# One decoder layer on eight cores: split only keys and values, the other products on raw float32 weights in column tiles

### What is the reference?

```python
hn = rms_norm(h, g)
q, k, v, fg, glu_in, gate_attn, gate_conv = split(hn @ w_in)     # 1024 each, fg 16, glu_in 2048
s = q @ k.T / 8 + cum_t - cum_s          # cum = cumsum(log_sigmoid(fg)), per head, causal
a = (softmax(s) @ v) @ w_attn_out
u = glu_in[:, :1024] * sigmoid(glu_in[:, 1024:])
c = depthwise_causal_conv(u, 31 taps) + b
c = silu(layer_norm(c)) @ w_conv_out + b_out
h = h + (sigmoid(gate_attn) * a + sigmoid(gate_conv) * c) @ w_out
h = h + square(relu(rms_norm(h) @ w_up)) @ w_down                 # width 4096
y = rms_norm(h)
```

### What was edited?

Only key and value weights are still split, with two buffers for each part. The queries, the gated unit, both gates and the two branch projections take the raw float32 piece, in two column tiles of 64 (the halo of the gated unit and the 16 last value rows in four strips of 32). Keys, queries, probabilities and values of the attention are float32 too. The ring has 25 rooms, and 12 more once the last split piece is used. The order is new: values first, then all queries, the whole gated unit, and the eight stages, in which `FILL` places the three units that are left and stage 3 the second half of the values. The probabilities are scaled by ScalarE instead of VectorE. The sum over features of the layer norm is begun on VectorE. GpSimd and VectorE go through the taps up to a step count per stage.

```diff
-RAW = 15
-HI = 6
+FILL = {1: "ga", 5: "gc", 6: "co"}
+CONV_STEP_AT = {0: 3, 1: 8, 2: 11, 3: 21}
+SPLIT_BUFS = 2
+RING = 25
+HN_ROOMS, SPLIT_ROOMS = 8, 2 * SPLIT_BUFS
...
@@ gpsimd
             select_heads(0)
-            for s in range(SPLIT_PIECES):
-                for p in range(1, PAIRS):
-                    if s == PIECE_AT[FILLERS[p - 1], 0]:
-                        select_heads(p)
...
-                for piece_, steps in ((PIECE_AT[FILLERS[2], 0], range(CONV_FIRST)),
-                                      (PIECE_AT[("k", 5), 0], range(CONV_FIRST, POOL_STEPS))):
-                    if s == piece_:
-                        pool.wait_ge(taps_halved, 1)
-                        for i in steps:
-                            multiply_taps(i)
+            select_heads(1)
+            pool.wait_ge(taps_halved, 1)
+            pool.wait_ge(u_ready, 2)
+            done = 0
+            for p in range(2, PAIRS):
+                end = CONV_STEP_AT.get(p - 1, POOL_STEPS)
+                for i in range(done, end):
+                    multiply_taps(i)
+                done = end
+                select_heads(p)
@@ scalar
+            def scale_probs(p):
+                act.wait_ge(inverted, p + 1)
+                A(probs[:, :], probs[:, :], ACT.Copy, scale=rinv[:, p:p + 1]).then_inc(normed, 1)
@@ vector
             for p in range(PAIRS):
                 row_lowest(p)
+                if p == 0:
+                    glu_product()
+                elif p != 4:
+                    take_out(p - 1)
+                invert_sum(p)
+                if p < 2:
+                    low_w(split_of(("k", p + 2)))
+                if p == 2:
+                    low_w(split_of(("v", 1), 0))
+                if p == 3:
+                    low_w(split_of(("v", 1), 1))
+                    low_w(split_of(("v", 1), 2))
...
+                if p == 5:
+                    centre()
+                    norm_and_silu()
+                copy_probs_tail(p)
+                if p == 3:
+                    low_w(split_of(("v", 1), 3))
+                    take_out(3)
+                    low_w(split_of(("k", 4)))
+                add_taps(CONV_STEP_AT.get(p, CONV_STEPS))
+                if p == 3:
+                    copy_values(1)
+                if p == 4:
                     dve.wait_ge(conv_sum, CONV_STEPS)
                     V.tensor_tensor(cv[:, :, :], cv[:, :, :], part(R_CB), ALU.add).then_inc(conv_s, 1)
+                    dve.wait_ge(conv_s, 1)
+                    sum_features(cv[:, :, :], 0, conv_summed)
+                if p == 6:
+                    conv_out()
@@ tensor
+            def unit_step(what, n, st, bank, b=0, start=True, stop=True):
...
                 for kk in range(2):
                     k = 2 * i + kk
+                    for f, s in enumerate(pieces):
+                        last = mm(ps[f * OWN:(f + 1) * OWN, bank, :], st[:, k, :], raw_of(s)[:, kk * CHUNK:(kk + 1) * CHUNK],
+                                  start=start and n == 0 and kk == 0, stop=stop and n == PER_CHUNK - 1 and kk == 1)
...
+            def glu_step(i):
+                pieces = [PIECE_AT[("glu", c), i] for c in range(4)]
                 for kk in range(2):
...
+                    for half, what in enumerate(("glu_value", "glu_gate")):
+                        for f in range(2):
...
+                            mm(ps[f * OWN:(f + 1) * OWN, GLU_BANKS[what], :], hx[:, k, HALO:XO], raw_of(s)[:, cols], **flags)
+                    for c, s in enumerate(pieces):
+                        last = mm(ps[c * STRIP:(c + 1) * STRIP, GLU_BANKS["glu_halo"], :], hx[:, k, 0:STRIP], raw_of(s)[:, cols], **flags)
...
+            turn_x(0)
+            turn_x(1)
+            for i, t in V0_STEPS[0]:
+                value_step(0, i, t)
...
+            forget_gate()
+            pe.wait_ge(v_by_act, 2)
+            for n in range(PER_CHUNK):
+                unit_step("q", n, hx_own, OWN_BANK)
+            pe.wait_ge(v_by_act, 3)
+            glu_step(0)
+            pe.wait_ge(v_by_dve, 2)
+            turn_unit("q")
+            for i in range(1, PER_CHUNK):
+                glu_step(i)
+            keys(0)
...
+            for p in range(PAIRS):
+                scores(p)
+                if p and p != 4:
+                    attend(p - 1)
...
+                if p == 5:
+                    pe.wait_ge(zero_set, 3)
+                    pe.wait_ge(conv_summed, 1)
+                    pe.wait_ge(act_took, ACT_TAKES["ga"])
+                    feature_mean(mean_ps, 0, mean_done)
...
+                if p in FILL:
+                    for n in range(PER_CHUNK):
+                        unit_step(FILL[p], n, cv if FILL[p] == "co" else hx_own, OWN_BANK)
...
+                if p == 3:
+                    pe.wait_ge(lowest_s, 4)
+                    for i in range(PER_CHUNK):
+                        if i == 1:
+                            turn_probs(3)
+                        if i == 2:
+                            attend(3)
+                        for t in range(FULL):
+                            value_step(1, i, t)
+                        tail_values(1, i)
+                if p == PAIRS - 1:
+                    pe.wait_ge(att_s, 6)
+                    for n in range(PER_CHUNK - 1):
+                        unit_step("ao", n, att, OWN_BANK)
+                else:
+                    keys(p + 1)
...
+                if p in FILL:
+                    turn_unit(FILL[p])
+                if p != 3:
+                    turn_probs(p)
```

More of the change, by code:

```diff
@@ L46 @@
 MASKED = 1.0e30
-KEY_TILES = [(t, min(P, T - t * P)) for t in range((T + P - 1) // P)]
-NKT = len(KEY_TILES)
+NKT = (T + P - 1) // P
+FULL = T // P
 TAIL = T % P
[L51 to L54, removed]
+KEY_TILES = [(t, min(P, T - t * P)) for t in range(NKT)]
+X_TILES = FULL + 1
+OWN_TILE = FULL
+X_ROWS = XO + TAIL
 HALF = T // 2
@@ L120, with _add_unit @@
[L120 to L127, removed]
+def _add_unit(what, b=0, rows=range(PER_CHUNK), chunks=2):
+    for i in rows:
+        for f in range(chunks):
+            _add((what, chunks * b + f), [i])
+FILL = {1: "ga", 5: "gc", 6: "co"}
+CONV_STEP_AT = {0: 3, 1: 8, 2: 11, 3: 21}
+_add_unit("v", 0, chunks=1)
+_add_unit("q")
+_add_unit("glu", chunks=4)
@@ L128 @@
+_add(("k", 0), [0])
+for _p in range(PAIRS):
+    if _p in FILL:
+        _add_unit(FILL[_p])
+    if _p == 3:
+        _add(("v", 1))
+    if _p < PAIRS - 1:
+        _add(("k", _p + 1), [0])
+_add_unit("ao")
+ROW_ORDER = {"up": (0, 2, 1, 3), "down": (0, 2, 1, 3)}
 MLP_ORDER = [("up", 0), ("up", 1), ("down", 0), ("up", 2), ("down", 1), ("up", 3), ("down", 2), ("down", 3)]
-SPLIT_PIECES = len(PIECE_AT)
 for _what, _b in [("wo", 0)] + MLP_ORDER:
-    for _i in ROW_ORDER[_what]:
-        for _f in range(2):
-            _add((_what, 2 * _b + _f), [_i])
+    _add_unit(_what, _b, ROW_ORDER.get(_what, range(PER_CHUNK)))
@@ L168 @@
[L168 to L181, removed]
@@ new lines, in last_split, with last_plain, _rooms @@
+def last_split(chunk):
+    return split_of(chunk, 0 if chunk[0] == "k" else PER_CHUNK - 1)
+def last_plain(what, b=0, chunks=2):
+    order = ROW_ORDER.get(what, range(PER_CHUNK))
+    return PLAIN_COUNT[PIECE_AT[(what, chunks * b + chunks - 1), order[-1]]]
+RING = 25
+HN_ROOMS, SPLIT_ROOMS = 8, 2 * SPLIT_BUFS
+N_SLOTS = RING + HN_ROOMS + SPLIT_ROOMS
+def _rooms():
+    slot, former = [], []
+    order = {s: n for n, s in enumerate(PIECE_AT.values())}
+    free = [(-1, i, None) for i in range(RING)]
+    late = order[SPLITS[-1]]
+    free += [(late, i, "splits") for i in range(RING, N_SLOTS)]
+    for s in range(N_PIECES):
+        free.sort(key=lambda room: room[:2])
+        at, i, what = free.pop(0)
+        slot.append(i)
+        former.append(what)
+        gone = order[s]
+        if s in SPLIT and s not in PLAIN_COUNT:
+            gone = max(order[SPLITS[SPLIT[s] - 1]], 0) + 0.5
+        free.append((gone, i, s))
+    return slot, former
@@ L273, in build @@
             relu = mlp("relu", [P, 2, KT, OWN])
[L274 to L282, removed]
+            g_fin = mlp("g_fin", [P, CHUNK])
+        v_rows = sb("v_rows", [P, NKT, CHUNK])
         with same_room() as mlp:
             h_rows, x_late = (mlp(name, [P, CHUNK]) for name in ("h_rows", "x_late"))
[L285 to L292, removed]
-        with same_room() as first:
[L294 to L299, removed]
+        keys_t = sb("keys_t", [P, 2, T])
+        q_pad = sb("q_pad", [P, PAIRS, P])
+        probs = sb("probs", [P, T])
+        pt = sb("pt", [P, NKT, P])
+        with same_room() as first:
+            gain_bc = first("gain_bc", [P, D])
+        u = sb("u", [P, KT, XO])
+        ug = sb("ug", [P, KT, XO])
+        with same_room() as first:
+            f_x, f_l, f_m, f_one = (first(name, [H, T]) for name in ("f_x", "f_l", "f_m", "f_one"))
+            wf_raw = first("wf_raw", [P, KT, H])
+            wf = first("wf", [P, KT, F_LO + H], F32R)
```

(268 more changed lines are left out.)

968 lines of the change are left out of this document (331 added, 637 removed).

### What did one profiled run look like?

The page is one execution under the profiler, slowest core; times in us unless marked ns, Lnnn a source line. Parts: engine busy times, 40 slices in busy tenths (PEclk is TensorE's granted clock), DMA queues, the critical chain, the costliest instruction groups (busy, mean ns, idle before and its releaser), DMA issues.

```text
span 330.9 us, 4226 instructions; the slowest of 8 cores (323.7 to 330.9 us)
## 1 busy us (share of the span) xinstructions
PE 287.7 (87%) x1608; PEld 206.9 (63%) x1608; DVE 193.0 (58%) x256; ACT 137.9 (42%) x197; POOL 72.3 (22%) x53
## 2 busy tenths in 40 slices
PE   0399999999999999997889999999989899666572
PEld 0287787898979788996767877887634333211120
DVE  0498846349578999999969389999610010000001
ACT  3479474555373458446111469777200100000111
POOL 3000000000009977899980001000000000000000
PEclk9999999999999999998979999999999999999998
DMA  6999992345573838888408769999999999999951
GB/s 139 297 340 338 347 281 104 127 129 164 155 198 128 242 122 265 257 256 237 140 9 233 226 203 293 316 338 273 345 334 321 288 351 331 334 335 323 349 199 33
DMA packets 22684, 80.24 MB, mean 243 GB/s; under 512 B 2587, under 2 KB 2971, under 8 KB 22665
## 3 DMA queue, kind: packets, MB, share of 16 engines
q1 hardware_dynamic: 22665, 79.98, 76.8%
HBM read 79.71 MB, written 0.26 MB: 242 GB/s over the span
## 4 chain that ended last, share of the span: by engine, by line
PE 58%; DVE 23%; DMA 15%; ACT 1%; issue 1%; SPq 1%; DVEq 0%; ACTq 0%
PE ps L1118 16%; PE ps L1160 13%; DVE w_lo L773 13%; PE ps L1131 7%; DMA raw<-weights 6%; DMA raw_extra<-weights 6%; PE ps L1237 5%; DVE cv L893 4%; PE ps L1143 4%; DMA x_rows<-x_all 3%; PE ps L1276 2%; PE ps L1221 2%; PE ps L1083 2%; PE ps L1252 2%; PE ps L1093 1%
## 5 line engine op out<-in xcount | busy, mean ns | idle before, releaser
L773 DVE TENSOR_TENSOR w_lo<-raw,w_hi 128x1024 fp32r<-128x1024 f32 x62 | 85.9, 1412 | 4.8 <-ACT w_hi L561 4.6
L514 POOL TENSOR_TENSOR products<-u,prm 128x496 f32<-128x496 f32 x28 | 64.7, 2353 | 24.8 <-DVE u L867 18.2
L561 ACT ACTIVATE w_hi<-raw 128x1024 fp32r<-128x1024 f32 x62 | 61.8, 1048 | 4.3 <-PE ps L1118 3.3
L1039 DVE TENSOR_TENSOR f_own<-relu 128x512 f32<-128x512 f32 x4 | 2.8, 692 | 64.3 <-ACT relu L746 64.3
L1237 PE MATMUL ps<-hn_hi,w_hi 128*128 128x264 f32 x128 | 27.2, 294 | 2.0 <-DVE k_lo L812 1.9
L1118 PE MATMUL ps<-w_hi,hn_hi 128*128 128x512 f32 x64 | 26.2, 409 | 2.0 <-DVE k_lo L812 2.0
L545 POOL TENSOR_TENSOR scratch<-h_rows,g_fin 128x248 f32<-128x248 f32 x1 | 0.7, 707 | 119.5 <-DVE h_rows L1049 119.5
L1237 PE MATMUL ps<-hn_lo,w_hi 128*128 128x264 f32 x128 | 26.8, 291 | 0.0
L1237 PE MATMUL ps<-hn_hi,w_lo 128*128 128x264 f32 x128 | 26.7, 291 | 0.0
L1118 PE MATMUL ps<-w_hi,hn_lo 128*128 128x512 f32 x64 | 25.6, 400 | 0.0
L520 POOL CAST sel_r<-cst 128x128 fp32r<-128x128 f32 x8 | 3.6, 453 | 94.2 <-PE ps L1255 94.2
(11 more groups left out here) (212 smaller groups left out, 544.1 us busy)
## 6 DMA issues: line engine op xcount, KB each, us to landing
raw<-weights SPq DMA_DIRECT2D x95, 512.0 KB, 10.8
raw_extra<-weights SPq DMA_DIRECT2D x24, 512.0 KB, 14.0
raw_hi<-weights SPq DMA_DIRECT2D x12, 512.0 KB, 19.6
raw_conv<-weights SPq DMA_DIRECT2D x7, 512.0 KB, 10.0
x_rows<-x_all SPq DMA_DIRECT2D x4, 512.0 KB, 11.2
raw_keys<-weights SPq DMA_DIRECT2D x2, 512.0 KB, 14.6
raw_q<-weights SPq DMA_DIRECT2D x2, 512.0 KB, 14.9
raw_pt<-weights SPq DMA_DIRECT2D x2, 512.0 KB, 17.0
```

The source lines that it names most:

```text
L514: nc.gpsimd.tensor_tensor(products[i % 2][:, :, :], windows, taps, ALU.mult).then_inc(conv_mult, 1)
L561: A(w_hi[:, s % HI, :], raw_of(s), ACT.Copy).then_inc(hi_by_act, 1)
L773: V.tensor_tensor(lo_of(s)[:, cols], raw_of(s)[:, cols], w_hi[:, s % HI, cols].bitcast(F32), ALU.subtract).then_inc(lo_by_dve, 1)
```

### What were the times without the change?

| | |
|---|---|
| time, median of 2 runs | 331.38 us (331.27 to 331.49) |
| profiled execution | 332.67 us, span of its slowest core 330.9 us |
| TensorE / weight loads / VectorE | 287.7 / 206.9 / 193.0 us busy |
| ScalarE / GpSimd | 137.9 / 72.3 us busy |
| DMA | 80.24 MB, mean 243 GB/s |
| granted TensorE clock | 0.984 to 0.992 of full speed |

### What happened to the run time?

Run time went up by 17.2%.

The changed kernel takes 390.29 us (median of 11 runs, 384.06 to 403.46) against 331.38 us before: ratio 1.172, 95% interval 1.165 to 1.180. It is slower, and far above the 344 us forecast.

A forecast was written before the change was run, and what follows sets the result against it. Bound before: TensorE, then from 100 us VectorE's splitting, up to the output projection; TensorE and loads behind it. Forecast: 222 us to the projection without waits + 46 us of convolution waits + 76 us behind = 344 us, range 325 to 357 us.

The forecast's parts named there:

- the cost of the raw products: TensorE, raw weights: 0.88 us per piece in two column tiles against 0.96 us split; 40 pieces save only 3 us.
- 79 us were forecast: VectorE: the low parts of 56 pieces, 1.4 us each, are removed, 79 us of its work.
- the right five places: TensorE waits for the convolution: pair 2 8 us, pair 3 3, key set 4 17, pair 5 12, then four taps 6.
- the wait ahead of key set 4: VectorE frees its bank only after ten taps: eight products less the last value quarter, 17 us.
- the path without the waits: Up to the output projection: without the convolution's waits it could start near 222 us instead of 238.5 us.
- the larger ring is full by then, so loads don't bound: Behind the output projection's start: 72 pieces take 64 us, turns, norms and output 12 us, with loads not bounding.
- the other way that the prediction named: Attention stages: if GpSimd keeps pace and the waits shrink to about 15 us, the time is 313 us.

### Why was the prediction wrong?

**The main cause.** The attention stages stand still for the convolution, and the loads behind them can't make up for it. TensorE waits for three things: a selector that GpSimd makes only behind a batch of products (17.0 us), a bank that VectorE frees only behind ten taps (9.4 us), and the mean that wants all taps (5.4 us), 31.8 us in sum on core 7, the quickest. Its scores of the eighth pair came 37.8 us later than before (254.8 against 217.0 us), and its end came 46.6 us later (370.3 against 323.7 us). With the same work but VectorE's batches of tap sums moved beside the key products, these waits fell to 7.6 us and the kernel took 349.4 us instead of 390.3 us, 41 of the 59 us that it had lost. With 4 of the 31 taps it took 348.7 us.

**What held: the cost of the raw products.** The prediction said that raw weights in column tiles cost about what split ones did. A unit of eight pieces took 7.02 us (7.07 us forecast from the kernel before), the gated unit 23 us (21 forecast), a key set 6.1 us (5.9 forecast). VectorE lost 99 us of busy time, where 79 us were forecast. None of this explains 59 us more, and the time that VectorE was spared became idle time.

**What held in kind, not in size: the waits.** TensorE's waits for the convolution were forecast at the right five places, as 46 us in sum, with a product of GpSimd at 2.35 us. That price came from the kernel before, where VectorE was busy 39 of 40 us beside it; with VectorE mostly idle the product took 1.50 us, and the waits were 31.8 us. The largest miss was the wait ahead of key set 4 (counted from 0), 17 us forecast and 9.4 us measured. The other way, the path without the waits was set too short: the output projection was to start at 222 us plus waits and started at 267.9 us on core 7, which leaves 236 us. In those 14 us are work behind the gaps at a lower clock (key sets 4 and 5 at 8.1 and 7.5 us, a unit at 8.9 us, together some 6 us over their price) and 5 us of wait for the low part of key set 5, whose splitting stands behind the exponential of pair 4 in ScalarE's program; the other 3 us were not followed up. The two errors cancelled by luck: 268 us was forecast for the start of the projection, and 267.9 us measured on this core.

**The step that failed: "the larger ring is full by then, so loads don't bound".** 76 us were given to the part behind the start of the projection, without a wait for a load; it took 102.4 us, of which TensorE waited 22.2 us for loads. The ring was full, but full means 25 rooms for 72 pieces. At the eighth scores 80 of 144 pieces were issued, before the change 86: 12 further rooms open only after the last key set, and the load queue held everything behind the 80th piece until the eighth scores. The 64 pieces left take 107 us (254.8 us to the landing of the last at 361.8 us), 1.67 us each, and TensorE, which needs 0.88 us for one, waits for them. With half the bytes of these pieces this part took 78.7 us, near the 76 us given. With only one edit, the two loads that wait in the queue for the eighth scores put 12 pieces further back, the quickest core took 355.7 us instead of 370.3 us, about the time of the nine pieces that were then in the ring early. In the changed kernel the end came 114.7 to 118.9 us behind the eighth scores on every core, whether these came at 254.8 or at 269.4 us; in the kernel before it was 106.8 us on core 7. So every microsecond of wait ahead of them was paid in full, and 9 us more, about the time of the six pieces fewer. The same step was in the other way that the prediction named, 313 us with waits of 15 us: with waits of 7.6 us the kernel still took 349.4 us.

**What was not in it at all: the clock.** The measured time is that of the slowest core. Core 3 came to the eighth scores at 269.4 us, 14.7 us behind core 7; its granted clock was 0.57 to 0.82 in the stretches from 120 to 240 us and 0.81 from 240 to 300 us (core 7: 0.72 to 1.00, then 1.00), and units took 8.6 to 10.4 us instead of 7.0. 3 us of the distance are its first tokens, which landed later. This makes up the rest: 344 us forecast, plus 26 us for the loads, gives 370 us, the span of core 7, and 18 us more that of core 3. The prediction took every duration from a kernel without gaps, at a clock of 0.98. The gaps alone don't settle why core 3 fell behind: with the same gaps, and only the two held loads moved, all cores of the profiled run came to the eighth scores at 254.9 to 258.8 us. That cause stays open.

**Is anything left?** With both edits, the batches beside the key products and the two held loads 12 pieces further back, the four cores of the die whose clock was not lowered took 328.0 to 333.1 us in the profiled run, against 322.1 to 331.5 us of the kernel before; their longest was 1.4% over that of the kernel before. So the design is then about level. What keeps it there was not tried one by one; the wait of the mean (6.8 us), the wait for the low part of key set 5 and the late 12 rooms are candidates.

### What carries over to other kernels?

When a change unloads one engine, ask in what order that engine's program now meets the others: a batch at the end of a stage with a two-deep buffer makes its producer stand still for the whole stage, and whatever stands behind the batch in either program is late. Here, moving the batches was worth 41 us. Then count, at the moment when the part bound by transfers begins, how many pieces can be loaded: rooms that are open by then, plus what the queue holds back; a gap ahead of that moment is paid in full unless the loads can run on through it. Take the price of an instruction from a place where its neighbours are as idle as they will be.

### What did the runs show of the hardware?

- The same GpSimd product (128x496, float32) took 2353 ns on average beside a VectorE that was busy 39 of 40 us with low parts, 1499 ns in the changed kernel, and 1672 ns when the batches of tap sums were spread beside the key products (each on the slowest core). The Trainium skill ("SBUF — State Buffer", section "SBUF: two separate sides") says that a VectorE instruction with two SBUF inputs and a GpSimd instruction that reads SBUF share one pair of ports and lock each other out. The records agree: the low part has two such inputs, and with products of GpSimd beside it eight of eleven took 1.96 to 2.08 us (from 141 to 168 us of the kernel before), against 1.22 us in the changed kernel while GpSimd had nothing to do (at 34 us of core 7).
- TensorE's granted clock fell towards the lower of its two levels (1.2 of 2.4 GHz) with the gaps: after 5.66 us without work the same group of score matmuls took 2.10 us that takes 0.89 to 1.16 us elsewhere. The Trainium skill ("TensorE: Matmul & The Clock Gate", section "What's actually happening") says that the clock has these two levels and that idling brings the lower one; the trace agrees for this group. A steady 0.81 followed from 240 to 300 us on core 3 and not on core 7, with TensorE busy for 56 of the 60 us; its cause stays open. It came by pairs of neighbouring cores: cores 2 and 3 had it in that stretch while cores 0 and 1 of the same die stood at 1.00, and in every run of the changed kernel the mean clocks of cores 0 and 1, 2 and 3, 4 and 5, 6 and 7 lie within 0.02 of each other.
- Four column strips together cost little more than one pair of column tiles: the four halo matmuls of the gated unit, 32 columns each, took 0.99 us for one block of rows, and the four matmuls beside them, two pairs of 64 columns, 1.87 us, so 0.94 us a pair.
